# ConvFFN in two halves of 32 rows, with the 3x3 convolution as four products of 2x2 patches

### What does this kernel compute?

```python
x = x + g1 * merge_mixers(z_f, z_y, z_g, hf + hb, w_fourier, w_lru_out, w_o)
x = x + g2 * conv_ffn(modulate(x, norm2_g, sh2, sc2), rows, ffn_w_up, ffn_conv_w, ffn_conv_b, ffn_w_down)
return rms_norm(x, final_g)

def conv_ffn(h, rows, w_up, conv_w, conv_b, w_down):
    b, n, _ = h.shape
    u = (h @ w_up).reshape(b, rows, n // rows, 2 * D_FF)      # 1024 -> 5632
    u = dwconv2d(u, conv_w, conv_b).reshape(b, n, 2 * D_FF)   # 3x3, depthwise, SAME
    gate, val = jnp.split(u, 2, axis=-1)
    return (jax.nn.gelu(gate) * val) @ w_down                 # 2816 -> 1024
```

### What does the change do?

The ConvFFN works on two halves of 32 rows. The grid is taken apart by row parity and column parity: a position is (2i + rp, 2j + cp), and x1 is stored to HBM in four such planes. The up-projection of a tile covers the half's 2048 positions in 4 chunks of 512 (one plane each) and one halo row of 64; the result goes to U, whose four padded planes (17 x 33) hold one position of each 2x2 patch. DMAs from 32 to 32 partitions (16 per tile) turn U into UT: there a partition is (place in the patch, one of 32 channels). One product with a 128 x 128 matrix of four by four diagonal blocks then takes a whole input patch to a whole output patch, so a 3x3 convolution of 2x2 outputs is 4 products, one for each of the 2x2 neighbouring input patches. 16 more DMAs turn the gated product P back to PB. The convolution of a tile is issued behind the up-projection of the next one. The weights of the up-projection are read once per half, those of the down-projection once for each 512 tokens. Residual and output go through GpSimd's queue.

```diff
-    x1_q = x1_s.rearrange("(q p) d -> q p d", p=128)
+    x1_q = x1_s.rearrange("(rp cp i j) d -> i rp cp j d", rp=2, cp=2, i=32)
...
+    PL = 17 * 33
+    RGP = 4
...
+    H2 = al("H2", [128, 8, 2112], BF16)
+    PB = al("PB", [128, 22, 2048], BF16)
+    U = al("U", [128, 2, 4, PL], BF16)
+    RG = [al(f"rgn{i}", [128, 2048], BF16) for i in range(RGP)]
...
+    UT = [al(f"UT{i}", [128, 2, 4, PL], BF16) for i in range(2)]
+    P = [al(f"P{i}", [128, 4, 512], BF16) for i in range(2)]
+    GTG = [al(f"GTG{i}", [128, 512], F32) for i in range(2)]
+    DG = [al(f"DG{i}", [128, 64, 32], BF16) for i in range(3)]
...
+    def u_evict(q, s, k, copy):
+        half = s // 22
+        use = u_use(s, k)
+        bank = ps[use % 4]
+        q.wait_ge("u_mm", use + 1)
+        q.wait_ge("u_dma", 256 * s)
...
+            dst = U[:, wi, 2 * (1 - rp) + 1 - cp, :].rearrange("p (i j) -> p i j", j=33)[:, rp:rp + 16, cp:cp + 32]
+            return copy(dst, bank[:].rearrange("p (i j) -> p i j", j=32))
...
+        def turn_u(s):
+            for k in range(9):
+                u_done(q, u_use(s, k))
+            q.wait_ge("v_mm", 8 * (s - 1))
+            if s == 22:
+                down_over(q)
+            for g in range(4):
+                for p in range(4):
+                    e.dma_start(out=UT[s % 2][32 * p:32 * p + 32, :, g, :], in_=U[32 * g:32 * g + 32, :, p, :]).then_inc(SEM["u_dma"], 16)
+
+        def turn_p(s):
+            c = s % 22
+            q.wait_ge("v_p", 4 * s + 4)
...
+            for g in range(4):
+                for p in range(4):
+                    e.dma_start(out=PB[32 * g:32 * g + 32, c, 512 * p:512 * p + 512], in_=P[s % 2][32 * p:32 * p + 32, g, :]).then_inc(SEM[f"p_dma{s % 2}"], 16)
+
+        for half in range(2):
+            for wi in range(2):
+                up_panel(half, 0, wi)
+            for c in range(22):
+                s = 22 * half + c
+                if c % 2 == 1 and c < 21:
+                    for wi in range(2):
+                        up_panel(half, c // 2 + 1, wi)
+                turn_u(s)
+                if c > 0:
+                    turn_p(s - 1)
+            for g in range(4):
+                down_panel(half, 0, g)
+            turn_p(22 * half + 21)
+            for u in range(8):
+                for g in range(4 if u == 0 else 0, 6):
+                    down_panel(half, u, g)
...
+        def up(s):
+            half, c = s // 22, s % 22
+            for k in range(9):
+                use = u_use(s, k)
+                if use >= 4:
+                    u_done(q, use - 4)
...
+                for wi in ((k // 4,) if k < 8 else (0, 1)):
+                    r = up_ring(half, c // 2, wi)
+                    ring_wait(q, r)
+                    w = WUP[r % RGP]
+                    for kc in range(8):
+                        if k < 8:
+                            o, rhs = ps[use % 4][:], H2[:, kc, (k % 4) * 512:(k % 4) * 512 + 512]
+                        else:
+                            o, rhs = ps[use % 4][:, 64 * wi:64 * wi + 64], H2[:, kc, 2048:2112]
+                        ins = e.matmul(o, lhsT=w[:, kc, (c % 2) * 128:(c % 2) * 128 + 128], rhs=rhs, start=kc == 0, stop=kc == 7)
+                ins.then_inc(SEM["u_mm"], 1)
+
+        def conv(s):
+            half = s // 22
+            q.wait_ge("u_dma", 256 * (s + 1))
...
+            for g in range(4):
+                for wi in range(2):
+                    q.wait_ge("v_dg", 2 * s + wi + 1)
+                    n = 4 * s + g - 2
+                    q.wait_ge("v_gelu" if wi == 0 else "v_p", n + 1)
+                    ut = UT[s % 2][:, wi, g, :].rearrange("p (i j) -> p i j", j=33)
+                    for nb in range(4):
+                        a, b = nb // 2, nb % 2
+                        m0 = (g * 4 + nb) * 4
+                        ins = e.matmul(ps[4 + 2 * (g % 2) + wi][:].rearrange("p (i j) -> p i j", j=32),
+                                       lhsT=DG[(2 * s + wi) % 3][:, m0:m0 + 4, :].rearrange("p o c -> p (o c)"),
+                                       rhs=ut[:, a:a + 16, b:b + 32], start=nb == 0, stop=nb == 3)
+                    ins.then_inc(SEM["v_mm"], 1)
...
+        for n in range(NT):
+            h_transpose(q, 0, n, first_banks(n), n - 2)
+        for half in range(2):
+            for c in range(22):
+                up(22 * half + c)
+                if c > 0:
+                    conv(22 * half + c - 1)
+            conv(22 * half + 21)
+            for u in range(8):
+                down(half, u)
```

More of the change, by code:

```diff
@@ L1 @@
+import itertools
 import numpy as np
@@ L1055, in build_program @@
[L1055 to L1068, removed]
@@ new lines, in build_program @@
+    WDP = [t[:].rearrange("p (kc c) -> p kc c", c=512) for t in RG]
+    dn_off = al.off
+    UT = [al(f"UT{i}", [128, 2, 4, PL], BF16) for i in range(2)]
+    P = [al(f"P{i}", [128, 4, 512], BF16) for i in range(2)]
+    GTG = [al(f"GTG{i}", [128, 512], F32) for i in range(2)]
+    DG = [al(f"DG{i}", [128, 64, 32], BF16) for i in range(3)]
+    dn_end = al.off
+    al = Alloc(pb_off)
+    XP = [al(f"XP{i}", [128, D], F32) for i in range(17)]
+    JUNKP = al("JUNKP", [128, D], BF16)
+    XSP = [al(f"XSP{i}", [128, D], F32) for i in range(2)]
@@ new lines, in build_program, with x1_rows @@
+    assert al.off <= dn_off - RGP * 4096
+    al = Alloc(dn_off)
+    XN = [al(f"XN{i}", [128, D], F32) for i in range(2)]
+    XSN = [al(f"XSN{i}", [128, D], F32) for i in range(2)]
+    XR = [al(f"XR{i}", [128, D], F32) for i in range(5)]
+    JUNKN = al("JUNKN", [128, D], BF16)
+    DT = [al(f"DT{i}", [128, 512], F32) for i in range(2)]
+    SOUT = small
+    NT = 17
+    def x1_rows(half, n):
+        if n < 16:
+            q_, iq = n // 4, n % 4
+            r0 = q_ * 1024 + (16 * half + 4 * iq) * 32
+            return [(0, 128, r0)]
+        rp, i = (0, 16) if half == 0 else (1, 15)
+        return [(32 * cp, 32, (2 * rp + cp) * 1024 + i * 32) for cp in range(2)]
@@ new lines, in npart, with h_buffers, h_loaded, h_stats @@
+    def npart(n):
+        return 128 if n < 16 else 64
+    out_v = out_d.rearrange("(i rp j cp) d -> rp cp i j d", rp=2, j=32, cp=2)
+    def h_buffers(half, n):
+        if half == 0:
+            return XP[n], XSP[n % 2], JUNKP
+        return XN[n % 2], XSN[n % 2], JUNKN
+    def h_loaded(q, half, n):
+        if half == 0:
+            q.wait_ge(f"xp{n // 4}", 64 if n < 16 else 32)
+        else:
+            q.wait_ge(f"xn{n % 2}", 16 * (n // 2) + 16 * len(x1_rows(half, n)))
+    def h_stats(q, half, n):
+        e, t, k = q.e, NT * half + n, npart(n)
+        sc = small[0:k, (2 * t) % 32:(2 * t) % 32 + 2]
+        x, _, junk = h_buffers(half, n)
+        h_loaded(q, half, n)
+        q.wait_ge("h_xs", t - 8)
+        e.activation(out=junk[0:k, :], in_=x[0:k, :], func=AF.Square, accum_out=sc[:, 0:1]).then_inc(SEM["h_sum"], 1)
+        q.wait_ge("h_sum", t + 1)
+        e.activation(out=sc[:, 1:2], in_=sc[:, 0:1], func=AF.Sqrt, bias=EPS_AP[0:k, 0:1], scale=1.0 / D).then_inc(SEM["h_rms"], 1)
@@ new lines, in h_scale, with h_transpose @@
+    def h_scale(q, half, n):
+        e, t, k = q.e, NT * half + n, npart(n)
+        sc = small[0:k, (2 * t) % 32:(2 * t) % 32 + 2]
+        x, xs, _ = h_buffers(half, n)
+        q.wait_ge("h_rms", t + 1)
+        e.reciprocal(out=sc[:, 1:2], in_=sc[:, 1:2]).then_inc(SEM["h_rcp"], 1)
+        q.wait_ge("h_rcp", t + 1)
+        q.wait_ge("h_tr", 2 * (t - 1))
+        e.tensor_scalar(out=xs[0:k, :], in0=x[0:k, :], scalar1=sc[:, 1:2], scalar2=None, op0=ALU.mult).then_inc(SEM["h_xs"], 1)
+    def h_transpose(q, half, n, banks, after):
+        e, t, k = q.e, NT * half + n, npart(n)
+        xs = h_buffers(half, n)[1]
+        q.wait_ge("h_xs", t + 1)
+        for hv in range(2):
+            q.wait_ge("h_eva" if hv == 0 else "h_evd", after + 1)
+            for c in range(4):
+                kc = hv * 4 + c
+                ins = e.transpose(ps[banks[hv]][:, c * 128:c * 128 + k], xs[0:k, kc * 128:(kc + 1) * 128], identf[0:k, 0:k])
+            ins.then_inc(SEM["h_tr"], 1)
@@ new lines, in h_evict_act, with h_evict_dve @@
+    def h_evict_act(q, half, n, bank):
+        t, k = NT * half + n, npart(n)
+        q.wait_ge("h_tr", 2 * t + 1)
+        for kc in range(4):
+            ins = q.e.activation(out=H2[:, kc, n * 128:n * 128 + k], in_=ps[bank][:, kc * 128:kc * 128 + k], func=AF.Identity,
+                                 bias=B2[:, kc:kc + 1], scale=S2[:, kc:kc + 1])
+        ins.then_inc(SEM["h_eva"], 1)
+    def h_evict_dve(q, half, n, bank):
+        t, k = NT * half + n, npart(n)
+        q.wait_ge("h_tr", 2 * t + 2)
+        for kc in range(4, 8):
+            ins = q.e.tensor_scalar(out=H2[:, kc, n * 128:n * 128 + k], in0=ps[bank][:, (kc - 4) * 128:(kc - 4) * 128 + k], scalar1=S2[:, kc:kc + 1],
+                                    scalar2=B2[:, kc:kc + 1], op0=ALU.mult, op1=ALU.add)
+        ins.then_inc(SEM["h_evd"], 1)
```

(254 more changed lines are left out.)

278 lines of the change are left out of this document (80 added, 198 removed).

### What did one profiled run look like?

The page is one execution under the profiler, slowest core; times in us unless marked ns, Lnnn a source line. Parts: engine busy times, 40 slices in busy tenths (PEclk is TensorE's granted clock), DMA queues, the critical chain, the costliest instruction groups (busy, mean ns, idle before and its releaser), DMA issues. The chain is left out here.

```text
span 4158.5 us, 48087 instructions; the slowest of 8 cores (4140.7 to 4158.5 us)
## 1 busy us (share of the span) xinstructions
PE 3211.5 (77%) x16992; PEld 1693.9 (41%) x16992; DVE 1472.1 (35%) x2255; ACT 1495.1 (36%) x2492; POOL 840.8 (20%) x296
## 2 busy tenths in 40 slices
PE   4118879933333299989886999989999998999998
PEld 1015544411110144444434545555454555545554
DVE  0034400067777644444442222232322223232222
ACT  0144501177776634444313314142232414223111
POOL 1011000011101000000003424334242433424241
PEclk8559989965556599999997999999999999999999
DMA  9929963200000155555553152422524242242423
GB/s 151 117 47 155 137 153 134 79 0 0 0 0 0 51 184 182 213 185 188 197 177 127 61 172 64 149 102 82 172 82 172 71 143 102 84 165 82 147 87 122
DMA packets 170717, 471.86 MB, mean 113 GB/s; under 512 B 13683, under 2 KB 61171, under 8 KB 168436
## 3 DMA queue, kind: packets, MB, share of 16 engines
q1 hardware_dynamic: 112006, 423.17, 29.6%
q0 software_dynamic: 58480, 45.62, 9.9%
HBM read 480.80 MB, written 65.54 MB: 131 GB/s over the span
## 5 line engine op out<-in xcount | busy, mean ns | idle before, releaser
L1301 POOL TENSOR_TENSOR DG<-identb,fcw 128x2304 bf16<-128x2304 bf16 x176 | 711.4, 4042 | 1192.0 <-PE ps L1183 1192.0
L1161 PE MATMUL ps<-H2W,rgn 128*128 128x320 bf16 x5632 | 809.6, 303 | 38.4 <-DVE GTG L1283 36.4
L1183 PE MATMUL ps<-UG,DG 128*128 128x504 bf16 (+1 forms) x3168 | 713.2, 380 | 63.3 <-DVE UG L1270 63.3
L1161 PEld LDWEIGHTS ps<-H2W,rgn 128*128 128x128 bf16 x5632 | 556.6, 99 | 282.8 <-issue 42.0
L1183 PEld LDWEIGHTS ps<-UG,DG 128*128 128x128 bf16 x3168 | 306.6, 98 | 420.7 <-issue 78.0
L1274 DVE SCALAR_TENSOR_TENSOR PB<-ps,fcb,GTG 128x512 bf16<-128x512 f32 x176 | 132.2, 751 | 651.5 <-PE ps L1183 441.6
L701 PE MATMUL ps<-LUB,GA 128*128 128x512 bf16 x128 | 73.4, 574 | 366.8 <-ACT LR L724 366.8
L1225 ACT ACTIVATE UG<-ps 128x320 bf16<-128x320 f32 x352 | 149.3, 434 | 455.5 <-PE ps L1161 455.3
L1195 PE MATMUL ps<-rgn,PB 128*128 128x512 bf16 x1408 | 305.2, 379 | 0.0
L1270 DVE CAST UG<-ps 128x320 bf16<-128x320 f32 x352 | 168.1, 489 | 383.6 <-PE ps L1161 383.6
L575 PE MATMUL ps<-CSB,ZF 128*128 128x512 bf16 x1024 | 224.5, 381 | 23.9 <-DMA CSB<-cs 23.9
(11 more groups left out here) (170 smaller groups left out, 3863.0 us busy)
## 6 DMA issues: line engine op xcount, KB each, us to landing
rgn<-wu_s SPq DMA_DIRECT2D x176, 512.0 KB, 4.1
rgn<-wd_s SPq DMA_DIRECT2D x176, 512.0 KB, 4.9
rb<-win_s SPq DMA_DIRECT2D x96, 512.0 KB, 6.2
CSB<-cs SPq DMA_DIRECT2D x16, 2048.0 KB, 8.7
XQ<-x SPq DMA_DIRECT2D x64, 512.0 KB, 6.7
X1W<-x_s SPq DMA_DIRECT2D x6, 3072.0 KB, 12.5
XA<-x SPq DMA_DIRECT2D x8, 2048.0 KB, 17.9
rb<-wr_s SPq DMA_DIRECT2D x32, 512.0 KB, 4.0
```

Of the source, the lines that this page charges most:

```text
L1161: ins = e.matmul(ps[bank][:, 0:320], lhsT=w2[wi][:, kc, sub * 128:sub * 128 + 128], rhs=h2[:, kc, 64 + half * 320:64 + (half + 1) * 320], ...
L1183: ins = e.matmul(o_ap, lhsT=lhs, rhs=r_ap, start=i_ == 0, stop=i_ == 8)
L1301: e.tensor_tensor(out=DG[:, c % 2], in0=identb[:].unsqueeze(1).broadcast_to([128, 18, 128]), in1=fcw[:, c, :].unsqueeze(2).broadcast_to([1 ...
```

### What were the times without the change?

| | us |
|---|---|
| median of 3 runs | 4156.38 |
| profiled execution, time | 4160.05 |
| its span, slowest core | 4158.5 |
| PE busy | 3211.5 (77%) |
| ACT busy | 1495.1 (36%) |
| DVE busy | 1472.1 (35%) |
| POOL busy | 840.8 (20%) |
| first load of the ConvFFN stage (x1) issued at | 2184.3 |
| its first up-projection matmul at | 2225.84 |

### What was predicted before the run?

TensorE was taken to bound the ConvFFN stage: 983 + 304 + 65 + 40 + 25 + 20 = 1437 us, with 2184 before it 3621. With 80 us added for copy stalls, the forecast was 3700 us, range 3600 to 3930.

### Did it help?

Change in run time: -11.0%.

The kernel takes 3716.47 us (median of 5 runs) where it took 4164.27 (median of 5 beside it). The ratio is 0.8899, with a 95% interval of 0.8847 to 0.8951: faster by 11%. The prediction was 3700 us, between 3600 and 3930. The ratio, like the times given for the experiments, leaves out executions in which the cores of one die ran at a lower granted clock (two of the five here). The profiled execution's slowest core spans 3714.9 us.

The account below looks back on a forecast made before the run.

Parts of the forecast that it names:

- a step of TensorE work: ConvFFN, one channel tile of one half: 64 x 0.216 + 16 short matmuls + 32 x 0.216 = 22.3 us.
- The 16 matmuls of 64 columns: Short matmuls within each ConvFFN step, taken at about 0.1 us each.
- copies that might stall it: 32 copies per step on one queue; at 0.74 us an issue, TensorE stalls some 2 us per step.
- allowance of 80 us: ConvFFN steps: 80 us added to the 3621 us sum for TensorE stalls behind the copies.
- start of the stage: Time ahead of the ConvFFN stage, entered in the sum as 2184 us.
- normalisation ahead of the first tile: ConvFFN start: 17 normalised tiles ahead of the first matmul instead of 5, some 65 us.
- the two runs of tiles with their ends: 44 ConvFFN steps, 983 us, plus about 20 us per half for a final convolution that cannot hide its copies.
- the two down-projections: End of each half: 1408 matmuls, 304 us, plus 25 for transposes and waits inside the first down-projection.
- tail: A term added on the path of the ConvFFN stage, 20 us.

### Why was the prediction right?

The kernel is faster by 11%, 3716 against 4164 us, because TensorE set the ConvFFN stage's pace before and the change takes matmul columns from it. The main cause is the convolution: four products per 2x2 patch cost 7.1 us per tile and half, where nine cost 16.0. With nine products put back and all else left, a step (one channel tile of one half) took 30.31 us in place of 22.49. The kernel then took 4076 us; on cores 0 to 3, whose granted clock was the higher in that run, the slowest took 4033 us where the slowest of the same four took 3706. So the products are worth some 330 us. The up-projection's fewer columns would give about 137 us by the two traces (4 x 4.35 us before, 14.28 after, 44 times); that is an estimate, and no run put them back. The prediction added up a step of TensorE work, 22.3 us against 8.24 x 4 = 33 before. For the gain that was the right mechanism; for the step as it is now it was not the whole of it.

**The step.** It was 22.49 us, close to 22.3, but made differently, and that the two agree is partly luck. The 16 matmuls of 64 columns were put at 0.1 us each and took 0.47 us together, so TensorE needs only 21.4 us. The copies add the other 1.1 us, about what the short matmuls were put too high. The prediction took TensorE for the limit, with copies that might stall it. With three of the four products left out the time stayed at 3716 us, so the copies hold the step. Merged to 8 copies of 128 partitions with the same bytes, they let the step fall to 21.41 us, TensorE never paused, and the kernel took 3629 us; with the three products left out as well it took 3465. In the kernel as it is, what holds the step is mostly SyncE's queue itself. The six steps measured are 10.3 us of issues of U's copies, 11.0 of P's, 0.5 of weight panels and 0.7 of gaps between them; in 440 us the queue waited only 10.0 us for evictions. Close behind comes the loop through the single buffer U: in one step 16 copies of U issue in 10.3 us, the next matmuls start 2.5 us after the last issue, TensorE fills U in 7.4, and the next copy is issued 1.4 us later, 21.5 in all, the last part of it behind P's copies. With one product and only P's copies merged, 165 of 440 us were free on the queue and the step was still 23.0 us, at a granted clock of 0.91: there the loop alone held it. So TensorE, the loop and the queue lie within about 1 us of each other.

**The copies' price.** A copy was put at 0.5 us, and at 0.74 in a backlog; at 0.5 the 32 copies would have filled 16 us of the step. U's took 0.64 us from issue to issue (10.25 / 16) and P's 0.63 to 0.73 (10.05 to 11.71 for 16), and that filled it; why some groups of P's copies take longer than others is open. A copy of 70.1 KB landed 2.1 us after its issue on SyncE's queue, one of 32 KB 1.8 us. The Trainium skill, in "DMA: Bandwidth & Descriptors", section "Anatomy of one DMA — SWDGE (gpsimd) path", gives a transfer that GpSimd issues about 2 us of fixed time, most of it until the last byte is confirmed; the landings here come near it, though SyncE issued them, and no run splits them. Making 8 copies of the 32 was worth 1.6% (ratio 0.8737 against 0.8899). The Trainium skill, in "DMA: Bandwidth & Descriptors", section "Rules for kernel authors", says that many small transfers should be merged into one large one; the run agrees.

**The sum.** Without its allowance of 80 us the prediction came to 3621 us; the profiled core took 94 more. Term by term, forecast and measured: start of the stage 2184 and 2199; normalisation ahead of the first tile 65 and 68.7; the two runs of tiles with their ends 983 + 40 and 513.6 + 517.7; the two down-projections 304 + 25 and 230.0 + 158.7; tail 20 and 27. The allowance was about right in size and wrong in place, so the closeness of 3716 to 3700 is luck in that part. Meant for copy stalls of 2 us per step, it was used up elsewhere: 60 us in the down-projections, 15 at the start, 7 in the tail, 4 in the first normalisation and 8 in the steps.

**The mis-sized term** is the first down-projection, with the second half's normalisation inside. The two down-projections were given 25 us over their matmuls' 304 and took 85; the first took 71 more than the second: 15 of transposes, TensorE pauses of 9 to 14 us before four of the groups, and a granted clock of 0.87 against 0.99. Loading that input from SyncE's queue, no longer behind the output tiles on GpSimd's, shortened the long pauses on the slowest core from about 14 to 9.5 us and the kernel to 3687 us, a step that its interval does not separate from none. What remains in the trace is VectorE's wait of about 10 us for a residual tile whose buffer waits for an output store; that this wait is the cause was not shown by a run.

**The start** came 17 us later on the same core (2181.8 before, 2199.2 after). By the two traces the mixer's last stage grew from 728.7 to 747.3 us on it, with 128 stores of x1 in place of 32 on the queue that also fetches its weights: TensorE's wait for those panels went from 53.3 to 64.5 us. No run isolated this.

### What carries over to other kernels?

When a change cuts the work of the engine that bounds a stage, add up the new resource's time in the same unit, one step, before calling it slack: 32 issues, the panels and the gaps between them took 10.3 + 11.0 + 0.5 + 0.7 = 22.5 us against 21.4 of matmuls, and from there further cuts of matmuls bring nothing (3716 us with four products and with one). A single buffer between an engine and a queue makes a loop whose length is issue, landing, refill and eviction in sequence; it can hold a step even when the queue has room, as it did here with one product and P's copies merged. Loads that share a queue or a buffer ring with stores of finished results can inherit their waits: moved to another queue, the loads of the second half's input cut a pause of 14.1 us to 9.5.

### What was not expected of the hardware?

An issue on SyncE's queue took about the same time in a row of issues, a median of 0.59 to 0.63 us, whether it moved 32 KB over 32 partitions, 70.1 KB over 32 or 280.5 KB over 128 (16 of 70.1 KB in 10.25 us; 4 of 280.5 KB in 2.64 us). Matmuls of 64 columns cost 0.029 us each in a stream (16 in 0.47 us from start to start) where the granted clock was 1.00. And the granted clock was lower where the copies left TensorE longer pauses: in 2300 to 2740 us it was 1.00 with four products per convolution and pauses of up to 1.8 us, and 0.91 with one product and pauses of about 3 us. Part of what fewer matmuls save is given back so: with one product and P's copies merged, 48 matmuls of the up-projection took 8.82 us where they take 7.53.
